# A vector-engine addition moved ahead of a subtraction in the last feed-forward stage, and two waits taken out of the DMA issuer's loop

## The chip, the cores and the metric

The kernel runs on one core of a Trainium2 chip. The metric is the time of one execution on the device, in microseconds (us); less is better. The core's engines have a program each and meet only through semaphores: TensorE (PE; its weight loads are PEld), VectorE (DVE), ScalarE (ACT), GpSimd (POOL) and SyncE (SP), which here only issues DMAs.

## The reference, cut to what matters

Two transformer blocks over 256 tokens of width 1024. The change touches only the feed-forward part at the end of the second block:

```python
u = rms_norm(h, norm_mlp_pre[l])
hid = jnp.square(jax.nn.relu(jnp.einsum("btd,df->btf", u, w_up[l])))   # 1024 -> 4096
m = jnp.einsum("btf,fd->btd", hid, w_down[l])                          # 4096 -> 1024
h = h + rms_norm(m, norm_mlp_post[l])
```

## The kernel before

All weights come from DRAM as a stream of tiles of 128 x 2048 floats (1 MB), through a ring `raw` of four slots. A tile m is loaded by SyncE (L3117) once the tile four places ahead of it in the stream has been split into a high part (ScalarE) and a low part (VectorE or GpSimd); TensorE multiplies with both parts.

The last feed-forward stage has 16 steps of 256 hidden features, j = 0 to 15. The stream there is up 0, up 1, down 0, up 2, down 1, ..., up 15, down 14, down 15. So down j+1 is four places behind down j-1, and takes its slot in `raw`.

The up products of a step are two blocks of 24 matmuls (`narrow_block`, L826, L827, L830). The down product is made as a 2 x 2 block product in seven multiplications instead of eight (`quarter_products`, L862 to L864), numbered 1 to 7. Products 1, 2, 3 and 5 take quarters or differences of quarters of the down tile itself; 4, 6 and 7 take three sums, kept in `sums_at[j % 2]`. These sums are formed so:

- SyncE loads down j into `raw` (L3117), and after that a quarter of it again into the third part of the sums (L3153), once `sums_low(j-2)` is through.
- GpSimd's queue holds `weight_blocks(j)`: it waits for the tile (`landed`), then issues an accumulating DMA of 256 KB onto the tile's third quarter in `raw` (L3025, signal `s_t1`), then a second one onto the sums (L3027, `s_q3`).
- VectorE's `weight_sums(j)` (L2892, L2894) adds two pieces of that altered tile into the first two parts of the sums. It waits for the tile, for `s_t1` of this j, and for `sums_low(j-2)`.
- ScalarE rounds the tile (`quarters_high`, L1997) and the sums (`sums_high`, L2003) to their high parts; VectorE subtracts to get the low parts, `split(downs[j])` (L2060) and `sums_low(j)` (L2899).

VectorE's order in step j is: `split(ups[j+1])`, `split(downs[j-1])`, `features_low(j-1)`, `sums_low(j-1)`, `token_blocks(j)`, `weight_sums(j)`. Its queue is in order: a wait in it holds up all that follows. SyncE's order is: load down j, third part of the sums of j, load up j+2, load down j+1. TensorE's order in step j is: `narrow_block(j, 0)`, products 4, 6, 7 of j-2, `narrow_block(j, 1)`, products 1, 2, 3, 5 of j-1.

Below, T(j) is the moment when `split(downs[j-1])` of step j is through on VectorE. It is what SyncE's load of down j+1 waits for (its `low` wait in `load`).

Of the kernel before, what the change touches and what calls it, by code (L numbers as in the profile page):

```python
# [149 lines left out]
def program(nc, wst, prm, msk, prm2, gains, lvl, xt, x, out):  # L150
    ctx = ExitStack()
    with ctx:
# [224 lines left out]
        def landing(sems, j):  # L377
            return sems[j % 2], 16 * (j // 2 + 1)
# [9 lines left out]
        def landed(m):  # L388
            return s_raw[m % RAW], 16 * (m // RAW + 1)

        def on_pool(m):
            _, l, name, j, _, _ = plan[m]
            if l < 2:
                if l == 0 and name == "in" and j == 4:
                    return plan[m][4] == 1
                return name == "out" and (j or plan[m][4]) or name == "in" and j in (2, 3, 5)
            if name == "gate":
                n = BRANCHES.index(j)
                return n == 1 or (plan[m][4] > 0 if n == 0 else (n, plan[m][4]) in ((2, 2), (3, 0), (3, 2)))
            return name == "branch" or name == "out" and j == 0 or name == "tok" and plan[m][4] == 1  # L400

        def low_shared(m):
            return plan[m][1] < 2 and plan[m][2:5] == ("out", 0, 0) or plan[m][1:5] == (2, "in", 4, 0)
# [19 lines left out]
        downs = [tile_at[2, "down", j, 0] for j in range(16)]  # L423
# [13 lines left out]
        def slot_before(m):  # L437

            if m in ups[2:]:
                return ups[ups.index(m) - 2]  # L440
            if m == downs[15]:
                return ups[14]
            if m in downs:
                return downs[downs.index(m) - 2] if downs.index(m) > 1 else last_out
            return order[nth[m] - SPL] if nth[m] >= SPL else None
# [7 lines left out]
        def parts(m):  # L453
            if split_slot(m) == ODD_SLOT:
                return odd_high, odd_low
            return whi[:, split_slot(m), :], wlo[:, split_slot(m), :]
# [1590 lines left out]
        def vector_program(e):  # L2047
            q = VQ

            def split(m):  # L2050

                if m is None or on_pool(m):
                    return
                w = plan[m][5]
                q.wait_ge(*hi[m])
                if slot_before(m) is not None:
                    q.wait_ge(*used[slot_before(m)])
                s = slice(CH // 2 if low_shared(m) else 0, w)
                high, low = parts(m)
                e.tensor_tensor(low[:, s], raw[:, m % RAW, s], high[:, s].bitcast(F32), ALU.subtract).then_inc(*lo_v(m))  # L2060
# [497 lines left out]
            def second_block():  # L2558
# [319 lines left out]
                def input_scale():  # L2878
                    means(n)
                    for t in range(2):  # L2880
                        q.wait_ge(*mean_sq[n, t])
                        v = e.scalar_tensor_tensor(zl[:, 6 + t:7 + t], zl[:, 4 + t:5 + t], 1e-6, zl[:, 4 + t:5 + t],
                                                   ALU.mult, ALU.mult)
                    v.then_inc(*dve("lp"))

                def weight_sums(j):
                    r, o = raw[:, downs[j] % RAW, :], sums_at[j % 2]
                    q.wait_ge(*landed(downs[j]))
                    q.wait_ge(*landing(s_t1, j))
                    if j > 1:  # L2890
                        q.wait_ge(*sums_lo[j - 2])
                    e.tensor_tensor(o[:, 512:1024], r[:, 1536:2048], r[:, 1024:1536], ALU.add).then_inc(*dve())  # L2892
                    q.wait_ge(*q.prev)
                    e.tensor_tensor(o[:, 0:512], o[:, 512:1024], r[:, 512:1024], ALU.add).then_inc(*summed_w(j))  # L2894

                def sums_low(j):
                    q.wait_ge(*sums_hi[j])
                    high, low = sums_parts(j)
                    e.tensor_tensor(low, sums_at[j % 2], high.bitcast(F32), ALU.subtract).then_inc(*sums_lo(j))  # L2899

                def token_blocks(j):
                    z = (cc, th)[j % 2][:, :, :]
                    if j:
                        q.wait_ge(*squared_u[j])
                        q.wait_ge(*tokens_lo[j - 1])
                    else:
                        for i in range(2):
                            q.wait_ge(*ff_low[2, j, i])
                        both = E[:, 0:2, :].rearrange("p f (h q) -> p f h q", h=2)
                        e.tensor_tensor(z, both[:, :, 0, :], both[:, :, 1, :], ALU.add).then_inc(*ff_sum(2, j))  # L2910
                        q.wait_ge(*ff_sum[2, j])
                        e.scalar_tensor_tensor(z, z, 0.0, z, ALU.max, ALU.mult).then_inc(*ff_glu(2, j))
                        q.wait_ge(*ff_glu[2, j])
                    g = z.rearrange("p f (t q) -> p (f t) q", t=2)
                    ts = token_sums.rearrange("p (i q) -> p i q", i=4)
                    e.tensor_tensor(ts[:, 0:2, :], g[:, 0:2, :], g[:, 1:4:2, :], ALU.subtract).then_inc(*dve())
                    q.wait_ge(*q.prev)
                    e.tensor_tensor(ts[:, 2, :], ts[:, 0, :], g[:, 3, :], ALU.add).then_inc(*dve())
                    q.wait_ge(*q.prev)
                    e.tensor_tensor(ts[:, 3, :], ts[:, 2, :], g[:, 2, :], ALU.subtract).then_inc(*tokens_sum(j))  # L2920

                def features_low(j):
                    m = downs[j]
                    q.wait_ge(*gh_done[m])
                    e.tensor_tensor(gl[:, j % 2, :, :], (cc, th)[j % 2][:, :, :], gh[:, j % 2, :, :].bitcast(F32),
                                    ALU.subtract).then_inc(*gl_done(m))
                    q.wait_ge(*tokens_hi[j])
                    e.tensor_tensor(tokens_low[j % 2], token_sums, tokens_high[j % 2].bitcast(F32),
                                    ALU.subtract).then_inc(*tokens_lo(j))
                weight_sums(0)  # L2930
                split(downs[0])
                for j in range(16):
                    if j == 1:
                        input_scale()
                    if 0 < j < 15:
                        split(ups[j + 1])
                    if j > 1:
                        split(downs[j - 1])
                    if j:
                        features_low(j - 1)  # L2940
                    if j == 15:
                        weight_sums(15)
                        split(downs[15])
                    if j:
                        sums_low(j - 1)
                    token_blocks(j)
                    if 0 < j < 15:
                        weight_sums(j)
                features_low(15)
                sums_low(15)  # L2950
                one, up, upper, side = E[:, 0, :], sums_at[0][:, 512:1024], sums_at[0][:, 1024:1536], E[:, 1, :]
# [38 lines left out]
            layer(0)  # L2990
            layer(1)
            second_block()


        def pool_program(e):
            q = GQ
# [22 lines left out]
            def weight_blocks(j):  # L3019
                m = downs[j]  # L3020
                q.wait_ge(*landed(m))
                if j > 1:
                    q.wait_ge(*hi[downs[j - 2]])
                    q.wait_ge(*sums_hi[j - 2])
                e.dma_start(raw[:, m % RAW, 1024:1536], wst[m, :, 0:512], accum_op=ALU.add).then_inc(landing(s_t1, j)[0], 16)  # L3025
                q.wait_ge(*landing(s_b22, j))
                e.dma_start(sums_at[j % 2][:, 1024:1536], wst[m, :, 1024:1536],  # L3027
                            accum_op=ALU.add).then_inc(landing(s_q3, j)[0], 16)
# [60 lines left out]
            for j in range(16):  # L3089
                weight_blocks(j)  # L3090
# [251 lines left out]
```

## Time and profile before

| | before |
|---|---|
| median of 3 runs | 1021.98 us (1021.62 to 1022.14) |
| the profiled execution, its own time | 1022.14 us |
| its span in the trace | 1020.8 us |
| granted TensorE clock, mean | 0.996 |
| busy: PE, DVE, ACT, POOL | 1005.6, 802.4, 608.1, 264.3 us |
| last feed-forward stage, steps 1 to 15 | from about 849 to 1005 us of the span |

The span is that of the instructions in the trace; the execution's own time is 1.34 us longer. In timelines, a number ahead of a duration is the start in us from the span's start; brackets tell how long the engine sat idle before that row and on whom it waited.

### The profile page before, as it was taken

What the parts mean: (1) busy time and instruction counts of PE and PEld (TensorE: products, weight loads), DVE (VectorE), ACT (ScalarE), POOL (GpSimd) and SP (SyncE); (2) the same over time, 40 slices, a digit from 0 to 9 for tenths busy, and PEclk for the clock granted to TensorE, in tenths of its full rate; (3) what the DMA queues carried; (4) which work ended last, traced back from release to release, by engine and by line L of the source; (5) the groups of instructions that cost most, each with busy time, mean ns of one, the idle gap of its engine ahead of it and who ended that gap; (6) DMA issues with size and microseconds to landing.
All of it is one profiled execution on the core that took longest, in us unless ns stands there. A gap on an engine that the chain in (4) does not pass through costs nothing.

```text
span 1020.8 us, 15382 instructions
## 1 busy us (share of the span) xinstructions
PE 1005.6 (99%) x5880; PEld 855.9 (84%) x5880; DVE 802.4 (79%) x1279; ACT 608.1 (60%) x928; POOL 264.3 (26%) x358
## 2 busy tenths in 40 slices
PE   9999999999999999999999999999999998999996
PEld 6877888888888877788888888998888887999995
DVE  6997569788777887578787778878765469989998
ACT  6575566545556465656455556845544457677674
POOL 0572600000000272700000005019947731111112
PEclk9999999999999999999999999999999999999999
DMA  9641445555555351365554554554445577999981
GB/s 361 235 158 58 178 152 206 195 177 207 204 172 183 107 212 42 130 227 187 205 206 165 206 176 155 189 183 140 149 166 180 204 227 240 276 257 289 255 248 52
DMA packets 34811, 192.88 MB, mean 189 GB/s; under 512 B 3889, under 2 KB 4017, under 8 KB 14385
## 3 DMA queue, kind: packets, MB, share of 16 engines
q1 hardware_dynamic: 30128, 183.50, 50.7%
q0 software_dynamic: 4608, 8.39, 5.1%
q8 instruction: 47, 0.77, 0.3%
q14 instruction: 28, 0.22, 0.1%
HBM read 190.82 MB, written 1.05 MB: 188 GB/s over the span
## 4 chain that ended last, share of the span: by engine, by line
PE 95%; DVE 3%; ACT 1%; issue 1%; DMA 0%; POOL 0%; SPq 0%; DVEq 0%
PE pb L808 12%; PE pb L670 9%; PE pb L671 9%; PE pb L673 8%; PE pb L813 7%; PE pb L887 4%; PE pb L888 4%; PE pb L886 4%; PE pb L830 3%; PE pb L827 3%; PE pb L826 3%; PE pb L862 2%; PE pb L863 2%; PE pb L864 2%; PE pb L815 2%; PE pb L1132 2%
## 5 line engine op out<-in xcount | busy, mean ns | idle before, releaser
L2060 DVE TENSOR_TENSOR wlo<-raw,whi 128x2048 fp32r<-128x2048 f32 (+1 forms) x118 | 266.5, 2263 | 74.6 <-ACT whi L1490 74.4
L1490 ACT ACTIVATE whi<-raw 128x2048 fp32r<-128x2048 f32 x143 | 268.0, 1878 | 43.8 <-PE pb L673 34.6
L3015 POOL TENSOR_TENSOR wlo<-raw,whi 128x256 fp32r<-128x256 f32 x268 | 206.8, 810 | 319.0 <-ACT whi L1490 315.5
L670 PE MATMUL pb<-whi,hb 128*128 128x512 f32 x336 | 134.2, 399 | 0.0
L808 PE MATMUL pb<-hb,whi 128*128 128x512 f32 x560 | 133.7, 389 | 0.0
L671 PE MATMUL pb<-wlo,hb 128*128 128x512 f32 x336 | 130.9, 390 | 0.0
L673 PE MATMUL pb<-whi,hb 128*128 128x512 f32 x320 | 124.9, 390 | 0.0
L808 PEld LDWEIGHTS pb<-hb,whi 128*128 128x128 f32 x560 | 105.1, 188 | 22.2
L813 PEld LDWEIGHTS pb<-hb,wlo 128*128 128x128 f32 x640 | 82.1, 191 | 3.1
L813 PE MATMUL pb<-hb,wlo 128*128 128x256 f32 x640 | 83.0, 283 | 0.0
L670 PEld LDWEIGHTS pb<-whi,hb 128*128 128x128 f32 x336 | 63.1, 188 | 14.5 <-issue 2.3
L671 PEld LDWEIGHTS pb<-wlo,hb 128*128 128x128 f32 x336 | 63.2, 188 | 12.1
L673 PEld LDWEIGHTS pb<-whi,hb 128*128 128x128 f32 x320 | 60.1, 188 | 12.8
L3043 POOL TENSOR_TENSOR sm<-sm 128x1 f32<-128x1 f32 x12 | 6.9, 586 | 244.0 <-DVE sm L2067 243.2
L887 PE MATMUL pb<-wlo,gh 128*128 128x512 f32 x160 | 62.4, 390 | 0.0
L888 PE MATMUL pb<-whi,gl 128*128 128x512 f32 x160 | 62.3, 390 | 0.0
L886 PE MATMUL pb<-whi,gh 128*128 128x512 f32 x160 | 62.3, 389 | 0.0
L1654 ACT ACTIVATE gh<-th 128x512 fp32r<-128x512 f32 x22 | 13.9, 632 | 76.4 <-DVE th L2445 76.4
L827 PE MATMUL pb<-hb,whi 128*128 128x256 f32 x240 | 58.8, 283 | 0.0
L826 PE MATMUL pb<-hb,whi 128*128 128x256 f32 x240 | 58.7, 282 | 0.0
L827 PEld LDWEIGHTS pb<-hb,whi 128*128 128x128 f32 x240 | 45.9, 191 | 1.1
L826 PEld LDWEIGHTS pb<-hb,whi 128*128 128x128 f32 x240 | 45.8, 191 | 1.2
(497 smaller groups left out, 2108.5 us busy)
## 6 DMA issues: line engine op xcount, KB each, us to landing
raw<-wst SPq DMA_DIRECT2D x159, 1024.0 KB, 4.8
raw<-wst SPq DMA_DIRECT2D x10, 512.0 KB, 4.3
sums<-wst SPq DMA_DIRECT2D x16, 256.0 KB, 4.9
raw<-wst POOLq DMA_DIRECT2D x16, 256.0 KB, 4.6
sums<-wst POOLq DMA_DIRECT2D x16, 256.0 KB, 5.7
gb<-gains SPq DMA_DIRECT2D x3, 512.0 KB, 6.0
XN<-xt SPq DMA_DIRECT2D x2, 512.0 KB, 5.2
X<-x SPq DMA_DIRECT2D x1, 1024.0 KB, 12.1
```

Source lines behind the costliest of these rows:

```text
L670: e.matmul(o, high[:, s], wh[:, k, :], start=first and k == 0, stop=False)
L671: mm = e.matmul(o, high[:, s], wl[:, k, :], start=False, stop=False)
L673: mm = e.matmul(o, low[:, s], wh[:, k, :], start=False, stop=last and k == 3)
L808: e.matmul(b[:, :], wh[:, k, s], hb2[:, k, :, :].rearrange("p i q -> p (i q)"), start=k == 0, stop=False)
L813: e.matmul(b[:, 0:L], wl[:, k, s], hh[:, k, :], start=False, stop=False)
L826: e.matmul(b, wh[:, k, s], hh[:, k, :], start=k == 0, stop=False)
L827: e.matmul(b, wh[:, k, s], hl[:, k, :], start=False, stop=False)
L886: e.matmul(o, ah, wh[:, k, c], start=j == 0 and k == 0, stop=False)
L887: e.matmul(o, ah, wl[:, k, c], start=False, stop=False)
L1490: e.activation(parts(m)[0][:, 0:w], raw[:, m % RAW, 0:w], ACT.Copy).then_inc(*hi(m))
L2060: e.tensor_tensor(low[:, s], raw[:, m % RAW, s], high[:, s].bitcast(F32), ALU.subtract).then_inc(*lo_v(m))
L3015: g = e.tensor_tensor(wlo[:, split_slot(m), s], raw[:, m % RAW, s], whi[:, split_slot(m), s].bitcast(F32), ALU.subtract)
```

## The change

`weight_sums(j)` moves from the end of VectorE's step to the place right behind `split(ups[j+1])`, ahead of `split(downs[j-1])`; for j = 15 it moves from behind `features_low(14)` to ahead of `split(downs[14])`. In GpSimd's `weight_blocks(j)` two waits go: the one for the high part of down j-2 and the one for the high part of the sums of j-2. Nothing is added, and no computation changes.

```diff
                     if 0 < j < 15:
                         split(ups[j + 1])
+                    if j:
+                        weight_sums(j)
                     if j > 1:
                         split(downs[j - 1])
                     if j:
                         features_low(j - 1)
                     if j == 15:
-                        weight_sums(15)
                         split(downs[15])
                     if j:
                         sums_low(j - 1)
                     token_blocks(j)
-                    if 0 < j < 15:
-                        weight_sums(j)
@@
             def weight_blocks(j):
                 m = downs[j]
                 q.wait_ge(*landed(m))
-                if j > 1:
-                    q.wait_ge(*hi[downs[j - 2]])
-                    q.wait_ge(*sums_hi[j - 2])
                 e.dma_start(raw[:, m % RAW, 1024:1536], wst[m, :, 0:512], accum_op=ALU.add).then_inc(landing(s_t1, j)[0], 16)
```

## Rows read from the trace of the kernel before

**Rows 1.** The page: the span, and busy time by engine.

```profile
span 1020.8 us, 15382 instructions
...
PE 1005.6 (99%) x5880; PEld 855.9 (84%) x5880; DVE 802.4 (79%) x1279; ACT 608.1 (60%) x928; POOL 264.3 (26%) x358
```

**Rows 2.** The chain of work over 860 to 988 us, by line.

```profile
by line: PE pb L830 18.0%; PE pb L827 18.0%; PE pb L826 17.9%; PE pb L862 15.5%; PE pb L863 15.5%; PE pb L864 15.3%
```

**Rows 3.** The waits, 800 to 1021 us: total us, times, longest.

```profile
POOL raw L3025 <- DMA raw<-wst: 117.5, 13, 13.3
...
POOL raw L3025 <- ACT shared_high L2003: 2.7, 1, 2.7
```

**Rows 4.** Timeline of DVE: step 4, and the start of step 5.

```profile
878.21 2.28 DVE L2060 TENSOR_TENSOR wlo<-raw,whi 128x2048 fp32r<-128x2048 f32 x1
880.41 2.28 DVE L2060 TENSOR_TENSOR odd_low<-raw,odd_high 128x2048 fp32r<-128x2048 f32 x1
882.61 0.68 DVE L2925 TENSOR_TENSOR gl<-th,gh 128x512 fp32r<-128x512 f32 x1
...
884.09 1.76 DVE L2899 TENSOR_TENSOR shared_low<-sums,shared_high 128x1536 fp32r<-128x1536 f32 x1 [0.20 <-ACT shared_high L2003]
...
887.44 0.69 DVE L2892 TENSOR_TENSOR sums<-raw 128x512 f32<-128x512 f32 x1
...
888.77 4.49 DVE L2060 TENSOR_TENSOR wlo<-raw,whi 128x2048 fp32r<-128x2048 f32 x2
```

**Rows 5.** Timeline of SP; of two merged issues the second starts 0.33 us before their end.

```profile
865.14 7.40 SPq L3117 DMA_DIRECT2D raw<-wst  x2
...
875.69 7.40 SPq L3117 DMA_DIRECT2D raw<-wst  x2
885.88 0.33 SPq L3153 DMA_DIRECT2D sums<-wst  x1
886.25 7.41 SPq L3117 DMA_DIRECT2D raw<-wst  x2
```

**Rows 6.** Timeline of POOL: the accumulating DMA of j = 2, 3, 4, 5.

```profile
851.75 0.87 POOL L3025 DMA_DIRECT2D raw<-wst  x1 [13.25 <-DMA raw<-wst]
...
865.80 0.87 POOL L3025 DMA_DIRECT2D raw<-wst  x1 [7.03 <-DMA raw<-wst]
...
877.36 0.87 POOL L3025 DMA_DIRECT2D raw<-wst  x1 [7.88 <-DMA raw<-wst]
...
889.40 0.88 POOL L3025 DMA_DIRECT2D raw<-wst  x1 [9.38 <-DMA raw<-wst]
```

**Rows 7.** L3025, issue to landing: all 16, then j = 3, 4, 5.

```profile
DMA to landing us min/median/max: 3.7/4.6/7.2
...
DMA to landing us min/median/max: 7.2/7.2/7.2
...
DMA to landing us min/median/max: 6.1/6.1/6.1
...
DMA to landing us min/median/max: 4.2/4.2/4.2
```

**Rows 8.** L3117, issue to landing: the 27 loads between 840 and 1021 us.

```profile
DMA to landing us min/median/max: 4.8/7.1/7.8
```

**Rows 9.** Timeline of DVE: the start of step 2.

```profile
856.17 2.28 DVE L2060 TENSOR_TENSOR wlo<-raw,whi 128x2048 fp32r<-128x2048 f32 x1
```

**Rows 10.** Timeline of PE: products of j = 13, then a block of step 15, then what follows.

```profile
990.76 0.40 PE L862 MATMUL pb<-odd_high,gh 128*128 128x512 f32 x1
...
993.51 0.28 PE L826 MATMUL pb<-hb,whi 128*128 128x256 f32 x1
...
996.38 0.40 PE L862 MATMUL pb<-shared_high,gh 128*128 128x512 f32 x1
```

**Rows 11.** Timeline of PE: the only wait over 1 us in the stage.

```profile
851.81 0.47 PE L862 MATMUL pb<-whi,gh 128*128 128x512 f32 x1 [3.18 <-DVE gl L2925]
```

**Rows 12.** Busy time by stretch: us, the engines, granted clock, DMA share, GB/s.

```profile
851.80:856.30 4.50, 4.49 (x13) 3.55 (x14) 4.40 (x8) 3.29 (x2) 0.82 (x1) 0.62 0.60 112
```

## The prediction

> **What bounds the kernel now.** I read the page first: TensorE is busy for 99% of the span [rows 1]. The chain of work confirms that this is a real bound in the stage of the change: between 860 and 988 us every link of it is a TensorE matmul, none a wait [rows 2]. So in that stage nothing on the other engines costs time, as long as it delivers before TensorE asks. The question is how near to late the other work is, and for that the timelines of VectorE, SyncE and GpSimd are laid beside each other for one step. One step takes 888.77 - 878.21 = 10.56 us, the same on VectorE as on TensorE, and VectorE has about 0.8 us of idle time in it (a wait of 0.2 us is shown, one of 0.6 us sits ahead of `token_blocks`) [rows 4]. The waits show what GpSimd's issue L3025 stood for: 117.5 us on the landing of the tile, only 2.7 us, once, on one of the two signals whose waits are removed [rows 3].
>
> **The removed waits.** The wait on the high part of down j-2 is implied already: down j takes that tile's slot, and SyncE loads it only after that high part is done. The wait on the sums' high part was the last to end once, for 2.7 us [rows 3], near the end (j = 15). Elsewhere the tile's landing is later. So this edit moves nothing in steps 1 to 14, and at j = 15 it brings a DMA forward that VectorE was not waiting for. Price: nothing; the cover is the wait for the tile. Bounds: -2.7 and 0 us. I take 0.
>
> **The moved addition.** Its work doesn't change: 888.77 - 887.44 = 1.33 us per step [rows 4]. What changes is who stands behind it. It needs the accumulating DMA of its own j. Before, it asked for it at the end of step j; now it asks right after the first subtraction of step j, and `split(downs[j-1])`, `features_low`, `sums_low` and the token differences stand behind it in VectorE's queue. And `split(downs[j-1])` is what releases the load of down j+1. Follow that round, for which each number is read from step 4:
>
> T(j), end of `split(downs[j-1])` -> SyncE loads down j+1 -> it lands, GpSimd issues the accumulating DMA -> that lands -> `weight_sums(j+1)` -> `split(downs[j])` = T(j+1).
>
> In the old order `weight_sums(j+1)` stood behind the `split(downs[j])` of its step, and what depended on it came one step later, so this round had two steps, 21.1 us, to close. In the new order it must close in one. Its length, link by link:
>
> 1. T(4) = 882.61 to the load: the second SyncE issue is at 875.69 + 7.40 - 0.33 = 882.76, so 0.15 us [rows 4, 5].
> 2. Load to the accumulating issue: down 4 was issued at 865.14 + 7.40 - 0.33 = 872.21 and GpSimd went on at 877.36, 5.15 us; down 5 took 882.76 to 889.40, 6.64 us [rows 5, 6]. Landing by itself ranges over 4.8 to 7.8 us, median 7.1 [rows 8]; the long ones are late in the stage, where the DMA of the step before is still running. In a longer step that DMA is done when the load starts, so I take the free one, 5.15 us.
> 3. Accumulating issue to landing: 3.7 to 7.2 us [rows 7]. It depends on how long before it the 1 MB load of the next up tile went out. At j = 3, 4, 5 the lead of that load was 0.66, 1.67 and 3.15 us [rows 5, 6], and landing took 7.2, 6.1 and 4.2 us [rows 7]. In the new order the third part of the sums goes out at T + 885.88 - 882.61 - 0.20 (idle) = T + 3.07, the up load 0.37 later, at T + 3.44 [rows 4, 5]; the accumulating issue is at T + 5.30. The lead is 1.86 us, and between 6.1 and 4.2 that gives 5.9 us (estimate).
> 4. Signal to VectorE: 0.1 us (estimate, from 0.15 at link 1).
> 5. `weight_sums` 1.33 us, `split` 882.61 - 880.41 = 2.20 us [rows 4].
>
> Sum P = 0.15 + 5.15 + 5.9 + 0.1 + 1.33 + 2.20 = 14.83 us per step, against 10.56. The shortest rows (4.8 and 3.7, with 0.15, 0.1 and 3.53) give 12.28; the longest (7.8, a quarter of a us more until GpSimd goes on, and 7.2) give 19.0. All are above 10.56. VectorE's own work, 9.8 us, fits into any of them.
>
> What is late next: TensorE, which waits for `split(downs[j-1])` in products 1, 2, 3, 5 about 4 us in each step. After the one long wait of the old stage, 3.18 us shown, the granted clock was 0.62 over the next 4.5 us [rows 11, 12], mostly the lower level, 1.2 GHz instead of 2.4. About 2 us of matmul time were lost, half the stretch. If this comes in each step, TensorE needs 12.6 us, still less than P: it fills the wait and isn't added.
>
> **The sum.** Step 1 changes the order only; step 2 still starts at 856.17 [rows 9]. Its accumulating DMA went out at 851.75 [rows 6] and has landed by about 856.4 (4.6, the median). T(2) = 856.17 + 2.20 + 1.33 + 2.20 = 861.90. The first round has TensorE a little late, so the up load and the accumulating DMA go out together as at j = 3: T(3) = 861.90 + 0.15 + 5.15 + 7.2 + 0.1 + 3.53 = 878.0. Eleven rounds more: T(14) = 878.0 + 11 x 14.83 = 1041.2.
> From T(14) TensorE does four products, 993.51 - 990.76 = 2.75 us, and a block, 996.38 - 993.51 = 2.87 us; from there the old kernel needed 1020.8 - 996.38 = 24.4 us to its end [rows 1, 10]. That is 30.0. The addition of j = 15 lay in this ending and can come off it (-1.33); the clock can add 2. I take 31. Span 1041.2 + 31 = 1072.2. The profiled execution's own time is 1.34 above its span and 0.16 above the median of the runs: 1072.2 + 1.34 - 0.16 = 1073.4, say 1073 us, 51 us or 5.0% slower.
>
> **Rivals.**
> *The DMAs run free.* With 10.56 us of the same traffic spread over a longer step, both may land as in the shortest rows, P = 12.28: T(3) = 874.2, T(14) = 1009.3, and with 30 and 1.2 the time is 1040. Rounds up to 13.3 give 1055. For it: less traffic per us. Against it: the up load goes out at the same place of the round whatever the step's length, so link 3 keeps its neighbour.
> The Trainium skill goes further ("DMA: Bandwidth & Descriptors", Anatomy of one DMA): 2.0 us plus bytes over 436 GB/s, which is 4.4 us for the tile and 2.6 us for the accumulating DMA; the round would be about 10.9 us and the time about 1025. No row of this stage is that short (4.8, 3.7), so the rows decide.
>
> *The DMAs stay crowded.* If the load keeps its median, 7.1 + 0.25, and the accumulating DMA takes 5.9, P = 17.0: T(3) = 880.2, T(14) = 1067.6, time 1100. For it: most rows of the old stage. Against it: those loads overlap the DMA of the step before, which has 4 us more to finish.
>
> *TensorE becomes the bound.* If the clock stayed low after each wait, TensorE's 10.56 us would be at most 21.1 per step, and the time 878 + 11 x 21.1 + 33 + 1.2 = 1144. Against it: a TensorE that is the bound doesn't wait, and the clock came back within 4.5 us [rows 12].
>
> *The other side: faster.* VectorE doesn't wait at all, because the accumulating DMA is there earlier without its gate, and the last step gains what was taken from its ending: 1022.0 - 1.33 = 1020.6 us. It decides if load and accumulating DMA together take no more than 10.56 - 0.15 - 0.1 - 3.53 = 6.8 us. The shortest rows add up to 8.5 [rows 7, 8], and the gate was last only once [rows 3].
>
> *No change:* the same, but the 1.33 us by which TensorE's first down product now starts later (`weight_sums(1)` stands ahead of `features_low(0)`, for which TensorE waited [rows 11]) eats the gain: 1022.
>
> **Chances and range.** The round as summed, P from 13.3 to 15.8, 1055 to 1088 us: 0.70. Free DMAs, 1040 to 1055: 0.12. Crowded, above 1088: 0.10. TensorE's clock: 0.03. Faster: 0.03. No change: 0.02. Slower is 0.95 in all (a measurement of this kernel can tell about 0.2% from no change). The range of 1045 to 1092 leaves out a third of the free case, most of the crowded one, the clock, and the two cases at 1021 and 1022, about 0.2.
>
> **What would show it.** In the new profile VectorE idles ahead of L2892 once per step from step 3 to 14, about 4 us, with the DMA into `raw` as releaser; starts of L2892 lie 14.8 us apart; the load of down j+1 still follows `split(downs[j-1])` by 0.15 us; TensorE waits at L862 for the low part of the down tile, about as long as the step has grown, less what the clock takes; PEclk dips in the last slices; GpSimd's wait ahead of L3025 is still for the tile. Wrong would be: no idle time ahead of L2892 (then the addition's data come by another way than I read), or steps of 10.56 us. The size is wrong if link 2 or link 3 differs: each us of either is 12 us of the result.

## The result and the profile after

The changed kernel takes 1069.78 us (median of 4 runs, 1067.52 to 1071.68) against 1021.8 us before (4 runs): the ratio is 1.0469, 95% interval 1.0446 to 1.0491. It is 48 us slower. Its span in the trace is 1069.8 us (that execution's own time is 1071.19 us), with a mean granted TensorE clock of 0.978.

The page first: the busy times of the engines and the chain of work that ended last. VectorE, ScalarE and GpSimd are busy for the same time as before, within 1.5 us [rows 1]; for them the 49 us of span are waiting. TensorE's busy time has grown by 17.5 us although its work hasn't; the rest of its 49 us is waiting.

```profile
span 1069.8 us, 15366 instructions
...
PE 1023.1 (96%) x5878; PEld 867.8 (81%) x5880; DVE 800.9 (75%) x1279; ACT 607.7 (57%) x928; POOL 264.2 (25%) x358
...
PE 82%; DVE 6%; issue 5%; DMA 5%; ACT 2%; POOL 0%; SPq 0%; DVEq 0%
```

The chain over 860 to 1030 us, which was TensorE alone before [rows 2], now runs mostly through the DMA and through "issue", time in which the profile shows nothing that VectorE waited for. It begins where the accumulating DMA has been issued and ends with the addition, so I read it as that DMA in flight; the runs with a longer and a shorter DMA test this below:

```profile
by line: DMA raw<-wst 30.2%; issue 27.2%; DVE odd_low L2060 6.5%; PE pb L830 4.5%; PE pb L827 4.2%; PE pb L826 4.1%; DVE wlo L2060 3.9%; PE pb L862 3.5%; DVE sums L2892 3.3%; DVE sums L2894 3.3%; PE pb L863 3.2%; PE pb L864 3.2%; ACT whi L1
```

The waits, 800 to 1070 us (total us, times, longest). The DMA issuer's wait for the high part of the sums [rows 3] is gone. New is VectorE ahead of the addition, 12 times, and TensorE for what stands behind it:

```profile
POOL raw L3021 <- DMA raw<-wst: 153.5, 14, 13.3
...
DVE sums L2892 <- issue: 50.3, 11, 5.9
PE pb L862 <- DVE gl L2925: 29.3, 12, 4.5
...
DVE sums L2892 <- DMA raw<-wst: 4.2, 1, 4.2
```

VectorE's timeline, step 5, which answers to step 4 of before [rows 4]. T(4) is 893.67, T(5) is 907.84, so the step is 14.17 us:

```profile
893.67 0.69 DVE L2925 TENSOR_TENSOR gl<-th,gh 128x512 fp32r<-128x512 f32 x1
...
897.53 2.29 DVE L2060 TENSOR_TENSOR wlo<-raw,whi 128x2048 fp32r<-128x2048 f32 x1
904.30 0.69 DVE L2892 TENSOR_TENSOR sums<-raw 128x512 f32<-128x512 f32 x1 [4.49 <-issue]
905.03 0.69 DVE L2894 TENSOR_TENSOR sums<-sums,raw 128x512 f32<-128x512 f32 x1
905.64 2.28 DVE L2060 TENSOR_TENSOR wlo<-raw,whi 128x2048 fp32r<-128x2048 f32 x1
907.84 0.68 DVE L2925 TENSOR_TENSOR gl<-cc,gh 128x512 fp32r<-128x512 f32 x1
```

The same round on SyncE (where the second of two merged issues starts 0.33 us before their end: the loads of down 5 and down 6 go out at 893.82 and 907.99) and on GpSimd:

```profile
883.02 11.13 SPq L3113 DMA_DIRECT2D raw<-wst  x2
896.65 0.33 SPq L3149 DMA_DIRECT2D sums<-wst  x1
897.02 11.30 SPq L3113 DMA_DIRECT2D raw<-wst  x2
```

```profile
898.99 0.87 POOL L3021 DMA_DIRECT2D raw<-wst  x1 [11.64 <-DMA raw<-wst]
...
913.10 0.87 POOL L3021 DMA_DIRECT2D raw<-wst  x1 [11.35 <-DMA raw<-wst]
```

Read as a ring: T(4) 893.67 -> load 893.82 -> accumulating DMA issued 898.99 (5.17 us) -> addition 904.30 (5.31 us) -> subtraction 905.64 -> T(5) 907.84 -> load 907.99, and so on. The same row of steps 3 and 14 gives T(3) = 879.67 and T(14) = 1036.47: eleven rounds take 156.8 us, 14.25 us each instead of 10.56.

```profile
879.67 0.68 DVE L2925 TENSOR_TENSOR gl<-cc,gh 128x512 fp32r<-128x512 f32 x1
1036.47 0.69 DVE L2925 TENSOR_TENSOR gl<-th,gh 128x512 fp32r<-128x512 f32 x1
```

TensorE in two steps (window, busy us by engine, granted clock, DMA share, GB/s), behind one step's length of the old kernel: the DMA engines were busy for 98% of that and are for about 70% now, and in the second step the clock is at the lower level for part of the time.

```profile
900.00:910.56 10.56, 10.56 (x71) 9.69 (x70) 9.67 (x11) 7.55 (x9) 1.78 (x2) 1.00 0.98 283
```

```profile
893.67:907.84 14.17, 11.02 (x71) 9.76 (x70) 9.57 (x11) 9.99 (x11) 1.75 (x2) 1.00 0.69 206
907.84:922.06 14.22, 12.37 (x69) 10.93 (x69) 9.58 (x11) 6.03 (x9) 1.75 (x2) 0.88 0.70 203
```

### The profile page after: what moved, and what is told of

It reads as the page before. It is cut to its first block, busy times and chain, and to the rows that moved or that the text cites. A ratio compares the mean times of both kernels' runs of the same rounds, so it can differ in the third digit from the quotient of the medians.

```text
span 1069.8 us, 15366 instructions
## 1 busy us (share of the span) xinstructions
PE 1023.1 (96%) x5878; PEld 867.8 (81%) x5880; DVE 800.9 (75%) x1279; ACT 607.7 (57%) x928; POOL 264.2 (25%) x358
## 4 chain that ended last, share of the span: by engine, by line
PE 82%; DVE 6%; issue 5%; DMA 5%; ACT 2%; POOL 0%; SPq 0%; DVEq 0%
PE pb L808 12%; PE pb L670 9%; PE pb L671 8%; PE pb L673 8%; PE pb L813 7%; DMA raw<-wst 5%; PE pb L887 3%; PE pb L888 3%; PE pb L886 3%; PE pb L815 2%; PE pb L1132 2%; PE pb L1085 2%; PE pb L734 1%; PE pb L733 1%; PE pb L735 1%
## 5 line engine op out<-in xcount | busy, mean ns | idle before, releaser
L808 PEld LDWEIGHTS pb<-hb,whi 128*128 128x128 f32 x560 | 105.1, 188 | 22.2
L1982 ACT ACTIVATE E<-pb 128x256 f32<-128x256 f32 (+1 forms) x32 | 12.6, 400 | 84.9 <-PE pb L830 84.9
L3021 POOL DMA_DIRECT2D raw<-wst x16 | 14.8, 926 | 153.5 <-DMA raw<-wst 153.5
## 6 DMA issues: line engine op xcount, KB each, us to landing
X<-x SPq DMA_DIRECT2D x1, 1024.0 KB, 12.3
```

The source lines that it names most:

```text
L808: e.matmul(b[:, :], wh[:, k, s], hb2[:, k, :, :].rearrange("p i q -> p (i q)"), start=k == 0, stop=False)
```

## The experiments

Each is compared with the old kernel's runs on the same chip (1021.7 to 1021.8 us). The theory is that of the prediction: a round of load, accumulating DMA, addition and subtraction has to close in one step. The rivals are named with each run.

**Which edit.** First the two edits apart. The DMA issuer's waits alone; j = 15 keeps one of them, so that two DMAs never count on one semaphore at once:

```diff
-                if j > 1:
-                    q.wait_ge(*hi[downs[j - 2]])
-                    q.wait_ge(*sums_hi[j - 2])
+                if j == 15:
+                    q.wait_ge(*hi[downs[13]])
```

> VectorE's order is the old one; of the two waits of the DMA issuer only the one of j = 15 on the high part of down 13 is left. Theory (the moved addition makes a round of load, accumulating DMA, addition and subtraction close in one step): no change, 1022 us within 0.2%, and the wait ahead of L3025 for the tile as long as before. Rival (the removed waits let the accumulating DMA crowd the loads): some of the 48 us shows here, 1030 us or more.

Measured: 1021.75 us, ratio 1.000 (0.999 to 1.0009). The waits were free, as far as this form shows.

Then the move alone, with both waits back:

```diff
                 q.wait_ge(*landed(m))
+                if j > 1:
+                    q.wait_ge(*hi[downs[j - 2]])
+                    q.wait_ge(*sums_hi[j - 2])
```

> The new order of VectorE with both waits of the DMA issuer put back. Theory: as the changed kernel, 1070 us within 0.3%, steps of about 14.2 us. Rival (the removed waits carry part of the loss): clearly below 1070, 1060 us or less.

Measured: 1069.73 us, ratio 1.0472 (1.0457 to 1.0488), VectorE's waits ahead of the addition 50.8 + 3.9 us. The whole loss is the move's, within the scatter of the runs.

**The accumulating DMA taken out of the round.** The addition reads another quarter of the tile:

```diff
                     q.wait_ge(*landed(downs[j]))
-                    q.wait_ge(*landing(s_t1, j))
...
-                    e.tensor_tensor(o[:, 512:1024], r[:, 1536:2048], r[:, 1024:1536], ALU.add)
+                    e.tensor_tensor(o[:, 512:1024], r[:, 1536:2048], r[:, 0:512], ALU.add)
```

> The new order, but the addition takes the first quarter of the tile in place of the third, so it needs the tile and not the accumulating DMA (the sums are other numbers; all else runs, and the one wait for j = 15 is kept). Theory: the round is 0.15 + 5.15 + 0.1 + 3.53 = 8.9 us, below 10.56, so the loss is gone: 1022 to 1024 us, and no idle time of VectorE ahead of the addition. Rival (the order by itself is at fault, since 1.33 us more stand ahead of every subtraction that TensorE waits for): most of the loss stays, 1050 us or more.

Measured: 1025.95 us, ratio 1.0036 (1.0023 to 1.005). Of 48 us 44 are gone, with the order unchanged; the time is 2 us above the range I had given. The timeline of VectorE shows where some of that went: it still waits for the tile in part of the steps (7.4 us in 7 waits). There the load takes 8.5 us (issued 906.68, landed at about 915.2), not 5.15, and the shortened round no longer closes in 10.56 us: the eleven steps from T(3) = 874.84 to T(14) = 994.62 take 10.89 us on average.

```profile
911.35 2.29 DVE L2060 TENSOR_TENSOR wlo<-raw,whi 128x2048 fp32r<-128x2048 f32 x1 [0.73 <-ACT whi L1490]
915.16 0.69 DVE L2891 TENSOR_TENSOR sums<-raw 128x512 f32<-128x512 f32 x1 [1.52 <-DMA raw<-wst]
```

TensorE's first down product is late too, by a wait of 4.51 us in place of 3.18 [rows 11], since `weight_sums(1)` stands ahead of `features_low(0)`.

**The length of the link.** If the DMA's landing is in the round, twelve times, then its size must show twelve times. Doubled to 512 KB:

```diff
-                e.dma_start(raw[:, m % RAW, 1024:1536], wst[m, :, 0:512], accum_op=ALU.add)
+                e.dma_start(raw[:, m % RAW, 512:1536], wst[m, :, 0:1024], accum_op=ALU.add)
```

> The changed kernel with the accumulating DMA of the addition doubled, 512 KB in place of 256 KB (it adds a second quarter of the tile too; the numbers differ). 7.87 MB in 30 such DMAs took 26.9% of 180.8 us of all DMA engines in the old stage, 1.6 us for each, so the link from issue to landing grows by about 1.6 us. Theory (that link lies in the round, 12 times): plus 12 x 1.6 = 19 us, about 1089 us (1083 to 1098). Rival (VectorE's wait is set by something else): 1070 to 1074 us.

and halved to 128 KB:

```diff
-                e.dma_start(raw[:, m % RAW, 1024:1536], wst[m, :, 0:512], accum_op=ALU.add)
+                e.dma_start(raw[:, m % RAW, 1024:1280], wst[m, :, 0:256], accum_op=ALU.add)
```

> The changed kernel with that DMA halved, 128 KB (it leaves out half of the third quarter's addition). Theory: the link shrinks by about 0.8 us, 12 times: minus 10 us, about 1060 us (1056 to 1065). Rival (what it waits for is fixed latency or other traffic): 1068 to 1070 us.

Measured: 1087.87 us (ratio 1.0648, 1.0634 to 1.0663) and 1060.59 us (1.0375, 1.0359 to 1.0391). Issue to landing, min/median/max, of the changed kernel, then of the doubled and of the halved DMA:

```profile
DMA to landing us min/median/max: 3.6/5.3/8.6
```

```profile
DMA to landing us min/median/max: 5.3/6.7/8.8
```

```profile
DMA to landing us min/median/max: 3.2/4.5/7.4
```

The medians are 1.4 longer and 0.8 shorter. T(3) and T(14), again for the doubled and then the halved DMA:

```profile
880.12 0.69 DVE L2925 TENSOR_TENSOR gl<-cc,gh 128x512 fp32r<-128x512 f32 x1
1053.17 0.68 DVE L2925 TENSOR_TENSOR gl<-th,gh 128x512 fp32r<-128x512 f32 x1
```

```profile
878.49 0.68 DVE L2925 TENSOR_TENSOR gl<-cc,gh 128x512 fp32r<-128x512 f32 x1
1027.75 0.68 DVE L2925 TENSOR_TENSOR gl<-th,gh 128x512 fp32r<-128x512 f32 x1
```

The steps between them are 15.73 and 13.57 us, 1.48 longer and 0.68 shorter than in the changed kernel; the times are +18 and -9 us. The link's length goes into the round about one to one.

**TensorE's slack.** Extra matmuls fill the place where TensorE waits:

```diff
                     free[up_bank(j, 1)] = ff_low[2, j, 1]
+                    q.wait_ge(*ff_low[2, j, 1])
+                    for _ in range(26 if j > 2 else 0):
+                        e.matmul(PB[0][:, L:2 * L], hh[:, 0, 0:128], hh[:, 0, :], start=True, stop=True)
                     quarter_products(j - 1, 1, 2, 3, 5)
```

> The changed kernel, and in its steps 3 to 15 TensorE runs 26 extra matmuls of 256 columns (about 26 x 0.12 = 3.1 us) into an unused half bank where it would wait for the down tile's low part. Theory (the round of the DMAs sets the step; TensorE's clock dips inside its own slack and costs only in the last step): steps stay at 14.2 us, the clock stays up, the ending is up to 2.8 us shorter: 1066 to 1071 us. Rival (TensorE's late or slow start is part of the loss): 12 x 3 us are added, 1090 us or more.

Measured: 1074.08 us, ratio 1.0509 (1.0495 to 1.0524): above the theory's range by 3 us, far below the rival's. The timeline shows that I had filled all of TensorE's slack: with the wait ahead of them the matmuls take 0.47 + 3.37 us, so TensorE needs about 14.4 us per step, as much as the round.

```profile
906.31 3.37 PE L1464 MATMUL pb<-hb 128*128 128x256 f32 x26 [0.47 <-ACT E L1985]
...
920.71 3.37 PE L1464 MATMUL pb<-hb 128*128 128x256 f32 x26 [0.47 <-ACT E L1985]
```

But the steps that grew did so in the DMA's link. Those that end with the additions of j = 7, 9 and 11 took 15.4 to 15.7 us, the others from 4 to 14 took 14.1 to 14.6, and in these three the accumulating DMA landed 6.4 to 6.9 us after its issue, with VectorE waiting for it. The longest (issued 955.84, 6.94 us to the addition):

```profile
962.78 0.69 DVE L2895 TENSOR_TENSOR sums<-raw 128x512 f32<-128x512 f32 x1 [6.02 <-issue]
```

The same with `range(14 ...)`, which leaves TensorE some slack:

> The changed kernel with 14 instead of 26 extra matmuls in steps 3 to 15. With 26, TensorE needed 14.4 us per step, just over the round of 14.2, and the time was 1074. With 14 it needs about 13.0. Theory: the round sets the step again at 14.2 us, TensorE idles about 1 us, its clock stays up, and only the last step gains by that: 1066 to 1070 us. Rival (TensorE's extra work is on the path anyway): between 1070 and 1074 us in proportion, 1072 us.

Measured: 1071.57 us, ratio 1.0497 (1.0480 to 1.0515), span 1069.4 us in the profiled execution; steps of 14.42 us (T(3) = 878.35, T(14) = 1036.94). The median lies above the theory's range and in the rival's (1070 to 1074), and it is 2 us above the changed kernel's, about as much as that kernel's own runs scatter; so the time alone doesn't decide. The trace does: behind the added matmuls TensorE still waits for VectorE in most steps (from 870 us on 11.4 us in 9 waits), so there they are not on the path.

```profile
893.14 0.47 PE L862 MATMUL pb<-odd_high,gh 128*128 128x512 f32 x1 [0.76 <-DVE gl L2928]
```

The 0.17 us by which a round is longer than in the changed kernel lie in the link from the accumulating issue to the addition: over steps 4 to 13 it is 5.57 us on average, 5.35 in the changed kernel. Why that DMA is slower in some steps, and whether the added matmuls have a part in it, no run shows. About 25 us of added TensorE work (13 times 1.93 us), 13 waits of 0.47 us ahead of it and a clock of 0.995 instead of 0.978 together moved the time by 2 us. TensorE's late start and slow clock are not what the middle steps cost.

**One step alone.** The old kernel, with the move in step 7 only:

```diff
                     if 0 < j < 15:
                         split(ups[j + 1])
+                    if j == 7:
+                        weight_sums(7)
...
-                    if 0 < j < 15:
+                    if 0 < j < 15 and j != 7:
                         weight_sums(j)
```

> The old kernel with the addition moved ahead of the subtraction in step 7 alone. Theory (the loss comes from a round that must close in each step; one stretched step is partly hidden by TensorE's slack of 1.8 us and caught up by VectorE's idle time): T(7) is 3.7 us later once, and the time grows by 1 to 3 us, 1023 to 1025 us. Rival (each moved wait disturbs the DMAs for good): more than 5 us.

Measured: 1027.35 us, ratio 1.0057 (1.0045 to 1.0070), +5.6 us. That is the size the rival named, and the theory's sum was too small; but the trace shows the theory's mechanism, not the rival's. T(7) comes 16.24 us after T(6) (919.66 and 903.42); VectorE waits for that DMA once, 4.27 us, and from step 9 on the additions again lie 10.56 us apart (934.99, 945.55): nothing is disturbed for good. The step costs more than 3.7 us for two reasons. The load of down 7, in a step as short and full as those of the old kernel, took 8.3 us to the accumulating issue (903.57 to 911.83). And TensorE waited 3.80 us and then ran its first products on the lower clock, one in 0.43 us instead of 0.23: the twelve took 4.41 us (920.49 to 924.90) instead of 2.75 [rows 10], 1.7 us more, where TensorE sets the pace of all following steps:

```profile
916.12 0.69 DVE L2892 TENSOR_TENSOR sums<-raw 128x512 f32<-128x512 f32 x1 [4.27 <-issue]
```

```profile
920.49 0.60 PE L862 MATMUL pb<-whi,gh 128*128 128x512 f32 x1 [3.80 <-DVE gl L2925]
921.74 0.63 PE L862 MATMUL pb<-whi,gh 128*128 128x512 f32 x1
923.02 0.63 PE L862 MATMUL pb<-whi,tokens_high 128*128 128x512 f32 x1
924.21 0.40 PE L862 MATMUL pb<-whi,tokens_high 128*128 128x512 f32 x1
924.90 0.28 PE L826 MATMUL pb<-hb,whi 128*128 128x256 f32 x1
```

3.8 + 1.7 = 5.5, of the measured 5.6.

**How far back must the addition go?** Behind `split(downs[j-1])`, so that the next load's release is no longer behind the wait (from the changed kernel, so the issuer's two waits stay out):

```diff
-                    if j:
-                        weight_sums(j)
                     if j > 1:
                         split(downs[j - 1])
+                    if j:
+                        weight_sums(j)
```

> The addition one place further back: right behind the subtraction of the down tile, still ahead of features_low, sums_low and the token differences. Theory (what matters is that the subtraction which releases the next load stands behind the wait): the round has two steps again, a wait of at most 1.5 us ahead of the addition per step, steps of 10.6 us, 1022 to 1026 us. Rival (any place earlier in the step makes VectorE wait for the DMA and costs that wait): the data still come 10.6 us after the load's release, so the loss is of the order of the full one, 1050 us or more.

Measured: 1042.05 us, ratio 1.0196 (1.0179 to 1.0213). Both expectations miss: 20 us, where I had expected 0 to 4 and the rival 28 or more. The steps are 12.3 us. SyncE and GpSimd show why (step 7: the load of down 8 goes out at 914.72 + 5.39 - 0.33 = 919.78):

```profile
914.72 5.39 SPq L3113 DMA_DIRECT2D raw<-wst  x2
926.47 0.33 SPq L3149 DMA_DIRECT2D sums<-wst  x1
926.84 5.40 SPq L3113 DMA_DIRECT2D raw<-wst  x2
```

```profile
926.94 0.87 POOL L3021 DMA_DIRECT2D raw<-wst  x1 [7.81 <-DMA raw<-wst]
```

```profile
934.72 0.69 DVE L2892 TENSOR_TENSOR sums<-raw 128x512 f32<-128x512 f32 x1 [2.88 <-issue]
```

The tile takes 7.2 us until the accumulating DMA goes out, and this takes 7.8 us more until the addition starts: 15.0 us from the load, where I had counted 10.6. What still stood behind the wait was `sums_low(j-1)`, which releases the third part of the sums and the next up load, and with the wait these go out at 926.47 and 926.84, at the same moment as the accumulating DMA (926.94). That they crowd it is my reading; it fits the old row with a lead of 0.66 us and a landing of 7.2. The round now has two steps: 15.1 to the addition, then 1.33 + 1.2 + 1.67 + 1.0 + 2.2 + 2.2 = 9.6 us of VectorE's work up to T(j+2), 24.7 us for two, 12.3 each. The trace has the same: from T(7) = 919.71 to T(9) = 944.41 it is 24.70 us.

If so, the addition behind `sums_low(j-1)` must cost nothing, though it asks earlier than in the old kernel:

```diff
                     if j:
                         sums_low(j - 1)
+                    if 0 < j < 15:
+                        weight_sums(j)
                     token_blocks(j)
-                    if 0 < j < 15:
-                        weight_sums(j)
```

> The addition behind sums_low(j-1), ahead of the token differences only (j = 15: as in the old kernel); the two waits of the DMA issuer are kept for j = 15 alone. Behind the split alone it cost 20 us, in steps of 12.3 us: load and accumulating DMA took 15 us from T(j), because the third part of the sums and the up load, released by sums_low, went out late, at the same moment as the accumulating DMA. Theory (what the wait holds back decides, and here it holds back no release of a load): links as in the old kernel, 11.3 us, while the addition is asked for 13.7 us after T(j): no idle time ahead of it, 1021 to 1023 us. Rival (every place ahead of the step's end costs, by how early it asks): 5 us or more.

Measured: 1022.14 us, ratio 1.0011 (1.0000 to 1.0021). It costs what can't be told from nothing (0.1%); VectorE waited for the DMA twice, 5.2 us in all, in spite of "no idle time". This fits the account by releases, but it is a weak test of it: the addition moved ahead by the 1.0 us of the token differences only, and in the old kernel the DMA had landed 3.9 us before it was asked for (877.36 + 6.1 = 883.5 against 887.44 in step 4) [rows 4, 6, 7]. That the loss goes by which releases stand behind the wait rests on the rings that the traces let one add up, 14.2 us in one step and 24.7 in two, and not on this run.

**A version that beats both.** The trace of before has one wait of TensorE in this stage, for the low features of step 0 [rows 11], and VectorE has them behind a subtraction that TensorE doesn't need yet. From the old kernel:

```diff
+                    if j == 1:
+                        features_low(0)
                     if 0 < j < 15:
                         split(ups[j + 1])
                     if j > 1:
                         split(downs[j - 1])
-                    if j:
+                    if j > 1:
                         features_low(j - 1)
```

> The old kernel, and in step 1 features_low(0) stands ahead of the subtraction of up 2 instead of behind it. It is the only work that TensorE waited for in this stage (3.18 us, granted clock 0.62 over the next 4.5 us). Theory: the subtraction's 2.2 us come off that wait, and if TensorE's pause gets short enough the clock stays up for 2 us more: 1018 to 1020 us, faster than both kernels. Rival (TensorE then waits for the low part of up 2 in its next block, or the low features are themselves late): 1021.5 to 1022 us.

Measured: 1019.27 us (11 runs) against 1021.77, ratio 0.9981 (0.9972 to 0.9991): faster by 2.5 us. TensorE's wait is 0.98 us instead of 3.18, and the granted clock behind it is 1.00 (before: 0.62 [rows 12]). The wait is 2.2 us shorter, and the twelve products behind it no longer lose 1.6 us to the clock (851.81 to 856.23 in the old kernel, 4.4 us and not 2.8). A second wait for the low features, 1.01 us at 861.14, is new: 2.2 + 1.6 - 1.0 = 2.8, of 2.9 us by which the spans differ (1020.8 and 1017.9).

```profile
849.35 0.47 PE L862 MATMUL pb<-whi,gh 128*128 128x512 f32 x1 [0.98 <-DVE gl L2925]
```

```profile
849.50:854.00 4.50, 4.50 (x28) 4.02 (x28) 4.50 (x4) 4.47 (x5) 0.86 (x1) 1.00 0.36 98
```

## Why the prediction held, and where its terms were off

- *What bounds the kernel.* Right: TensorE alone before; the moved wait made the round of the two DMAs and VectorE's work between them the bound, and the chain of the new kernel shows it.
- *The removed waits are free.* Held in the form tried (1.000 with one wait left for j = 15; and with both put back beside the move, 1069.73 against 1069.78). The form with none left in the old order wasn't run.
- *The round.* Right in every link of a full step but one. T to the load 0.15 (0.15 measured), load to the accumulating issue 5.15 (5.17 and 5.11 at j = 5, 6), addition and subtraction 3.53 (3.54). The mis-sized term is link 3 with link 4, from the accumulating issue to the addition: 5.9 + 0.1 us forecast, 5.31 measured at j = 5, 5.42 at j = 6, 5.35 on average over j = 4 to 13. I had interpolated between an old row with a lead of the up load of 1.67 us and one of 3.15; in the new trace a lead of 2.0 us (897.02 to 898.99) comes with a landing in 5.2. But the lead doesn't settle it: at j = 12 it is 1.87 us and the landing takes 6.7. Steps are 14.25 instead of 14.83 us: -6.4 us in eleven rounds.
- *The start.* T(3) was 878.0 forecast and is 879.67 (+1.7). 0.3 us of that is a later start of step 2 (856.46, not 856.17). The rest is link 3 again, 8.70 us to the addition and not 7.3: there the accumulating DMA goes out 0.2 us ahead of the up load and takes 8.6 us, more than any old row (7.2): in a crowded place my longest row wasn't a bound.
- *The ending.* 31 us forecast, 1069.8 - 1036.47 = 33.3 measured (+2.3). Two steps were read wrongly. TensorE's products 1 and 2 need `features_low` too, which starts only at T, so 0.8 us belong ahead of them: TensorE starts at 1037.30.

```profile
1037.30 0.77 PE L862 MATMUL pb<-odd_high,gh 128*128 128x512 f32 x1 [3.76 <-DVE gl L2925]
1038.72 0.63 PE L862 MATMUL pb<-odd_high,gh 128*128 128x512 f32 x1
```

The lower clock costs 2.75 us there, not 2: the twelve products take 5.26 us and not 2.75, the block 3.11 and not 2.87. And taking the addition of j = 15 off the ending saved 0.3 us, not up to 1.33: from the end of step 15's first block the old kernel needed 24.4 us, the new one 1069.8 - 1045.67 = 24.1. The subtraction of down 15 also waits for ScalarE's high part, so it couldn't start earlier.
- *What it adds up to.* -6.4 + 1.7 + 2.3 = -2.4 us on the span: 1072.2 forecast, 1069.8 measured. That it is so near is luck in part, as 6.4 us one way and 4.0 the other cancel. The median is 1069.78, 1073 was forecast; 48 us slower, 51 forecast.
- *Two sums that don't come out as written.* A round of 15.8 us gives 878 + 11 x 15.8 + 31 + 1.2 = 1084 us, not 1088; and the round by the Trainium skill's figures is 0.15 + 4.4 + 2.6 + 0.1 + 3.53 = 10.8 us, not 10.9. Neither bears on the forecast of 1073.
- *What the profile would show.* VectorE's idle time ahead of L2892 came in steps 3 to 14, 4.2 to 5.9 us, but the profile puts 11 of the 12 down to "issue" and one to the DMA. The DMA is the cause all the same: the doubled and halved DMAs moved it.
- *The rivals.* Free DMAs (the Trainium skill, "DMA: Bandwidth & Descriptors", Anatomy of one DMA, 2.0 us plus bytes over 436 GB/s) would have given a landing of 2.6 us for 256 KB; the runs show 3.6 at the least and 5.3 in the median, and the size moved it: 4.5, 5.3 and 6.7 us for 128, 256 and 512 KB. The Trainium skill states that fit for DMAs issued on GpSimd's path. The tile's load goes out on SyncE, so the 4.4 us for it in the prediction is an estimate beyond that case; from its issue to the accumulating issue 5.11 to 5.17 us were measured. Crowded loads at 7.35 us didn't come in the changed kernel, but nearly did in the kernel with the addition one place further back (7.2 us). TensorE's clock fell and came back in the steps, and stayed inside TensorE's slack until the last step.
- *Estimates in the expectations that missed:* the addition one place further back (20 us, not 0 to 4) and the single step (5.6 us, not 1 to 3), both because DMA links were taken as constants where other loads went out beside them, and the second also because the clock's loss isn't covered once TensorE sets the pace. The kernels with extra matmuls (3.1 and 1.6 us above their ranges) and the one with another quarter (2 us above) missed by the same kind of term, a DMA link that was longer in some steps.

## What to carry to other kernels

An in-order queue's wait costs what is released from behind it. Before moving a wait ahead, list what each instruction behind it releases, follow each release around to the wait itself, and count in how many steps that ring must close: here two steps (21.1 us for 6.8 + 4.2 + 1.33 + 4.4 = 16.7 us of links) became one (10.56 us for 14.2). And add the links up with the traffic that will then run beside them: the same 256 KB took 3.6 to 8.6 us in one kernel.

## What the runs showed of the hardware that was not expected

- The landing of one accumulating DMA of 256 KB goes with how long before it a 1 MB load went out on SyncE's queue, but not by that alone. In the changed kernel it took 8.6 us at -0.2 us of lead and 5.0 to 5.3 at 1.9 to 2.0 (j = 4, 5, 6), yet 6.7 at 1.87 (j = 12); in the kernel with the addition behind the split 7.7 at 0.1, yet 5.4 at -0.4 (j = 5: issued 890.46, the load at 890.90). What makes the difference is open.
- A wait of 0.98 us left TensorE's clock up; waits of 3.18 and 3.80 us were followed by about 3.5 us at the lower level (0.43 us per 512-column product instead of 0.23), one of 3.76 us by 5.7. After a wait of 0.62 us at 894.50 the clock stayed at 1.00, after one of 3.35 us at 908.67 the step's mean was 0.88. In the next step a wait of 1.86 us, at 922.89, was followed by the lower level too, from 923.69 on.
